# A decoder layer's feed-forward on one Trainium2 core: gate and up projections by seven block products instead of eight

## Chip, cores and metric

The kernel runs on one core of one Trainium2 chip. The metric is the device time of one execution in microseconds (us); lower is better. Only the last phase of the kernel, the feed-forward, is touched.

## What is computed

The reference is one inference step of a hybrid decoder layer on 1024 prompt rows and 8 sample rows (T = 1032 rows in the kernel). Three branches are merged into a residual stream, and a gated feed-forward ends the layer. Only this end matters here:

```python
h = x + z @ p['w_o']
f = rmsnorm(h, p['norm_ffn'])
return h + (jax.nn.silu(f @ p['w_ffn_gate']) * (f @ p['w_ffn_up'])) @ p['w_ffn_down']
```

The model width is 1024 and the hidden width 2816, all in float32.

## The kernel before, in words

Everything lies with channels on the 128 partitions and rows along the free dimension: `h` is 8 tiles of 128 x 1032. A float32 product is made of three passes of the single-pass type `float32r`: each operand is split into a high part (rounded copy) and a low part (the rest), and high x high, high x low and low x high are summed in PSUM (`triple`, lines 2295 to 2302).

The function `tail` holds the phase in question. It projects the three branches and merges them (`w_up`), applies `w_o` (8 groups of 72 matmuls), and then runs the feed-forward in FFG = 11 iterations, each on 256 of the 2816 hidden channels. One iteration takes six weight units of 128 x 1024 (512 KB each): gate, up, gate, up, and two down units. Of the normalization, the per-channel gain is folded into the input `f`; the per-row factor `rstd` is multiplied on afterwards.

In an iteration the engines do this, each in the order written out in the code:

- PE: four units of 72 matmuls each (8 input tiles, 3 passes, 3 column chunks of 344; line 2300) into two accumulators of three PSUM banks, then 16 down groups of 9 matmuls (line 2360), one for each half of the hidden channels and each of the 8 output tiles: 432 matmuls of 344 columns.
- SP loads one weight unit after another into two slots of `raw` (line 2142), each as soon as the slot's last unit has been split.
- ACT makes the high part of each unit (line 2205), the sigmoid (2210) and the high part of the activation (2215).
- POOL (GpSimd) makes the low part of each unit (2265), multiplies the gate by its sigmoid (2269) and by `rstd` (2271), and makes the low part of the activation (2275).
- DVE (VectorE) takes gate and up out of PSUM with a multiplication (2424, 2427) and adds each down group onto `h` in two instructions (2431 for two thirds, 2432 for the last third).

Iterations 1 to 10 are loops in hardware (`Fori`), iteration 0 stands apart. Before it, DVE adds `w_o`'s result to `h` (2410) and makes the low part of `f` (2412), ACT the high part (2193) and squares (2196), POOL sums the squares (2258), PE sums them over partitions with a matrix of ones (2346), ACT takes the root (2198) and DVE the reciprocal (2415).

## Time and profile before

| what | us |
|---|---|
| median of 3 runs (lowest, highest) | 2555.88 (2555.78, 2561.94) |
| the profiled execution, own time | 2562.72 |
| its span, first to last instruction | 2561.0 |
| of it from the first feed-forward matmul to the last down group | 1798.0 to 2556.7 |
| busy in the span: PE, DVE, ACT, POOL | 2387.1, 1111.7, 714.8, 655.6 |

How to read the rows below: a line L2300 is line 2300 of the kernel; names such as `tl_acc<-tl_x_hi,up_w_hi` are the output and the inputs of an instruction; PEld is PE's loading of weights, which overlaps its matmuls; the durations of matmuls overlap too, so their spacing is read from their starts.

### The profile page before, as it was taken

What the parts mean: (1) busy time and instruction counts of PE and PEld (TensorE: products, weight loads), DVE (VectorE), ACT (ScalarE), POOL (GpSimd) and SP (SyncE); (2) the same over time, 40 slices, a digit from 0 to 9 for tenths busy, and PEclk for the clock granted to TensorE, in tenths of its full rate; (3) what the DMA queues carried; (4) which work ended last, traced back from release to release, by engine and by line L of the source; (5) the groups of instructions that cost most, each with busy time, mean ns of one, the idle gap of its engine ahead of it and who ended that gap; (6) DMA issues with size and microseconds to landing.
All of it is one profiled execution on the core that took longest, in us unless ns stands there. A gap on an engine that the chain in (4) does not pass through costs nothing. (4 is left out here: it accounts for less than half of the span.)

```text
span 2561.0 us, 38074 instructions
## 1 busy us (share of the span) xinstructions
PE 2387.1 (93%) x14375; PEld 2193.7 (86%) x14375; DVE 1111.7 (43%) x2158; ACT 714.8 (28%) x1315; POOL 655.6 (26%) x395
## 2 busy tenths in 40 slices
PE   7999877989989989989967899999999999999999
PEld 7997547878889778889856566999999999999999
DVE  5476013435346474465426121663333343434434
ACT  5222011233243544554325100432211111111111
POOL 2113101112211011011004121235443434434343
PEclk9998789999999999899868999999999999999999
DMA  5324425225524131130016343642111111111112
GB/s 179 108 94 149 136 60 165 73 70 181 135 76 115 40 101 41 40 88 30 21 45 190 108 135 97 224 149 96 46 43 48 49 41 49 41 49 48 42 49 82
DMA packets 135387, 226.31 MB, mean 88 GB/s; under 512 B 30842, under 2 KB 93178, under 8 KB 134652
## 3 DMA queue, kind: packets, MB, share of 16 engines
q1 hardware_dynamic: 117596, 190.98, 24.4%
q0 software_dynamic: 5664, 21.79, 2.5%
q10 hardware_dynamic: 12000, 11.80, 1.6%
q8 instruction: 85, 1.39, 0.2%
q14 instruction: 42, 0.34, 0.1%
HBM read 176.80 MB, written 55.08 MB: 91 GB/s over the span
## 5 line engine op out<-in xcount | busy, mean ns | idle before, releaser
L1129 PE MATMUL att_facc<-h_hi,att_w_hi 128*128 128x344 f32 x960 | 338.0, 352 | 57.9 <-DVE att_zf L1309 44.9
L1129 PE MATMUL att_facc<-h_lo,att_w_hi 128*128 128x344 f32 x960 | 314.9, 328 | 0.0
L1129 PE MATMUL att_facc<-h_hi,att_w_lo 128*128 128x344 f32 x960 | 314.7, 328 | 0.0
L2300 PE MATMUL tl_acc<-tl_x_hi,up_w_hi 128*128 128x344 f32 x1248 | 265.8, 321 | 1.3 <-ACT tl_tmp L2198 1.3
L2300 PE MATMUL tl_acc<-tl_x_lo,up_w_hi 128*128 128x344 f32 x1248 | 264.9, 320 | 0.0
L2300 PE MATMUL tl_acc<-tl_x_hi,up_w_lo 128*128 128x344 f32 x1248 | 263.4, 319 | 0.0
L2265 POOL TENSOR_TENSOR up_w_lo<-up_raw,up_w_hi 128x1024 fp32r<-128x1024 f32 x64 | 153.9, 2404 | 415.2 <-ACT up_w_hi L2205 415.2
L1129 PEld LDWEIGHTS att_facc<-h_hi,att_w_hi 128*128 128x128 f32 x960 | 188.2, 196 | 72.4 <-DVE att_zf L1309 42.6
L1167 ACT ACTIVATE att_pr<-att_S,att_nmx 128x63 f32<-128x63 f32 (+8 forms) x192 | 109.8, 572 | 472.2 <-DVE att_nmx L1328 471.9
L1024 POOL TENSOR_TENSOR att_w_lo<-att_raw,att_w_hi 128x1024 fp32r<-128x1024 f32 x40 | 97.9, 2449 | 559.7 <-ACT att_w_hi L1162 559.7
L2205 ACT ACTIVATE up_w_hi<-up_raw 128x1024 fp32r<-128x1024 f32 x64 | 67.9, 1062 | 587.7 <-PE tl_acc L2300 392.7
L2300 PEld LDWEIGHTS tl_acc<-tl_x_hi,up_w_hi 128*128 128x128 f32 x1248 | 209.4, 188 | 4.4 <-DVE up_z L2432 2.5
L2300 PEld LDWEIGHTS tl_acc<-tl_x_lo,up_w_hi 128*128 128x128 f32 x1248 | 211.2, 189 | 0.0
L2300 PEld LDWEIGHTS tl_acc<-tl_x_hi,up_w_lo 128*128 128x128 f32 x1248 | 207.9, 188 | 0.0
L1129 PEld LDWEIGHTS att_facc<-h_lo,att_w_hi 128*128 128x128 f32 x960 | 188.3, 196 | 8.1 <-issue 7.7
L1309 DVE TENSOR_TENSOR att_zf<-att_facc,h_rstd 128x344 f32<-128x344 f32 x120 | 61.8, 515 | 293.3 <-PE att_facc L1129 292.9
L1129 PEld LDWEIGHTS att_facc<-h_hi,att_w_lo 128*128 128x128 f32 x960 | 187.7, 196 | 0.0
L2431 DVE TENSOR_TENSOR up_z<-tl_acc,up_z 128x688 f32<-128x688 f32 x176 | 153.9, 875 | 24.2 <-PE tl_acc L2360 4.3
L1092 PE MATMUL att_tp<-per_ident,att_pr 128*128 128x128 f32 x592 | 108.7, 298 | 15.8 <-DVE att_pr L1337 15.8
L2427 DVE TENSOR_TENSOR tl_tmp<-tl_acc,tl_tmp 128x1032 f32<-128x1032 f32 x22 | 27.1, 1233 | 220.9 <-PE tl_acc L2300 214.7
L2424 DVE TENSOR_TENSOR tl_tmp<-tl_acc,tl_tmp 128x1032 f32<-128x1032 f32 x22 | 27.1, 1232 | 211.3 <-PE tl_acc L2300 211.2
L1179 ACT ACTIVATE att_ptr<-att_tp 63x128 f32<-63x128 f32 (+4 forms) x256 | 98.1, 410 | 72.1 <-PE att_tp L1092 71.6
(382 smaller groups left out, 4689.9 us busy)
## 6 DMA issues: line engine op xcount, KB each, us to landing
up_raw<-in_w_ff SPq DMA_DIRECT2D x66, 512.0 KB, 3.6
z<-att_zf SPq DMA_DIRECT2D x120, 172.0 KB, 4.1
att_raw<-in_w_in SPq DMA_DIRECT2D x40, 512.0 KB, 4.3
tl_tmp<-z SPq DMA_DIRECT2D x24, 516.0 KB, 5.7
fr_raw<-in_w_in SPq DMA_DIRECT2D x14, 512.0 KB, 5.4
zn<-fr_x SPq DMA_DIRECT2D x10, 516.0 KB, 2.9
fr_x<-in_xT SPq DMA_DIRECT2D x8, 644.0 KB, 10.2
up_raw<-in_w_up ACTq DMA_DIRECT2D x10, 512.0 KB, 3.8
```

The source lines that it names most:

```text
L1024: pool.tensor_tensor(w_lo[:, u % 2], raw[:, u % 2], w_hi[:, u % 2].bitcast(F32), ALU.subtract).then_inc(f_lo, 1)
L1092: mm = pe.transpose(tp[tg % 2][:, (t % 4) * P:(t % 4 + 1) * P], pr[:, J % 2, t * P:(t + 1) * P], per["ident"][:])
L1129: mm = pe.matmul(facc[:, 0:CW], w[:, u % 2, k, :], h[:, k, c * CW:(c + 1) * CW], start=(x == 0), stop=(x == 23))
L1167: act.activation(pr[:, J % 2, 0:n], S[J % 2][:, 0:n], ACT.Exp, bias=nmx[:, J % 2:J % 2 + 1], accum_out=rs[:, J % 2:J % 2 + 1]).then_inc(s_ ...
L1179: act.activation(ptr[0:w, vg % 4, 0:m], tp[tg % 2][0:w, 0:m], ACT.Copy).then_inc(s_te, 1)
L1309: dve.tensor_tensor(zf[:, g % 4], facc[:, 0:CW], per["rstd"][:, c * CW:(c + 1) * CW], ALU.mult).then_inc(f_ev, 1)
L2205: act.activation(w_hi[:, u % 2], raw[:, u % 2], ACT.Copy).then_inc(whi_done, 1)
L2265: pool.tensor_tensor(w_lo[:, u % 2], raw[:, u % 2], w_hi[:, u % 2].bitcast(F32), ALU.subtract).then_inc(wlo_done, 1)
L2300: mm = pe.matmul(a[:, c, 0:CW], wt[:, s, k, :], x[:, x0, c * CW:(c + 1) * CW], start=first and n == 0, stop=last and n == 2)
L2424: dve.tensor_tensor(gj, acc[0][:, :, 0:CW], chunks(rstd), ALU.mult).then_inc(ev_done, 1)
L2427: dve.tensor_tensor(gj, acc[1][:, :, 0:CW], gj, ALU.mult).then_inc(ev_done, 1)
L2431: dve.tensor_tensor(chunks(h[:, m])[:, 0:2], acc[m % 2][:, 0:2, 0:CW], chunks(h[:, m])[:, 0:2], ALU.add).then_inc(ev_two, 1)
```

## The change

Iterations 1 to 10 are rewritten; iteration 0 keeps its products, with its rows in another order in memory. In each later iteration the two gate/up pairs are made one after the other. For a pair, the gate and up weights are a 2 x 2 block matrix (gate or up; even or odd input tiles), the input is a 2 x 2 block matrix (even or odd tiles; first or second half of the rows, 516 each). Their product is computed from seven block products (Winograd's form of Strassen's method). Each product is 4 tiles x 3 passes x 2 column chunks of 258 = 24 matmuls. Three of the seven inputs are the tiles as they are; four are sums and differences, made once (`differences`) while iteration 0 runs. Four of the seven weight blocks are sums of blocks, made for each pair (`sums` on DVE, `sums_s2` on POOL); the sum is written where the low part will stand. All seven weight blocks are then split by ACT and POOL as half units (`w_high`, `w_low`, 512 elements per partition) through a ring of four slots. Products are added up partly in PSUM, partly by DVE (`pair`); results of a pair are handled by row halves a and b.

The down product of all 11 iterations goes in three parts: output tiles 0 to 3 with the first hidden half, tiles 4 to 7 with both halves summed in PSUM, tiles 0 to 3 with the second half: 12 groups instead of 16, with the same 144 matmuls. The hardware loops are written out. `rstd` is made in two parts.

Around iteration 0 the order is this. DVE makes the first of the four sets of differences while `w_o` still runs, and each other set, with its low part (`vt_low`, 2064 elements), between two results of iteration 0; ACT makes their high parts. PE forms the row sums of squares for two thirds of the rows behind the sixth input tile of the first unit (`row_sums`, into banks of their own) and for the last third behind that unit. Down group q = 1 waits for the last up result, group q = 4 for the second half of the activation.

The diff, cut to its core. The old code, the helpers that only compute positions, and iteration 0 are left out; `c` is the number of a half unit, `n` of a pair (20 in all), `r` of a product in it. `w_low` and `sums` write the same memory, so `sums` waits as `w_high` does for the product four half units back.

```diff
+        def bank_of(n, r):
+            return (0 if n % 2 == 0 else 3, 1, 2)[(0, 1, 0, 2, 0, 2, 0)[r]]
...
+        def acc_of(n, r):
+            b = 2 * bank_of(n, r)
+            return bank[:, b:b + 2, 0:CH]
...
+        def slot_free(eng, c):
+            p = c - 4
+            if p < 0:
+                eng.wait_ge(mm_done, G_O + (7 if c < 2 else 8))
+                return
+            what, i, x, r = kind(p)
+            if what == "one":
+                eng.wait_ge(gu_mm, p + 1)
+            elif what == "pair":
+                eng.wait_ge(p_mm, NPR * x + r + 1)
+            else:
+                eng.wait_ge(d_mm, ND * i + (4, 8, 8, 12)[2 * x + r])
...
+                        if x < 2:
+                            sp.wait_ge(flo, NC0 + NC * (i - 1) - 2 + 2 * x)
+                        else:
+                            n += x // 2 - 1
+                            if x % 2 == 0:
+                                sp.wait_ge(flo, first_of(n) + 3)
+                                sp.wait_ge(s_done, sums_no(n, 5))
+                            else:
+                                sp.wait_ge(flo, first_of(n) + NPR)
                 sp.dma_start(raw[:, u % 2], src).then_inc(wr_in[u % 2], 16)
...
+            def w_high(c):
+                if c >= NC0 + NC * (FFG - 1):
+                    return
+                if not summed(act, c):
+                    slot_free(act, c)
+                    raw_in(act, c, False)
+                act.activation(fw_hi[:, c % 4], w_source(c), ACT.Copy).then_inc(fhi, 1)
...
+            def copy_p1(n):
+                act.wait_ge(p_mm, NPR * n + 1)
+                if n >= 2:
+                    act.wait_ge(pev_d, 4 * n - 4)
+                act.activation(halves(gate_up(n)[0]), acc_of(n, 0), ACT.Copy).then_inc(pev_a, 1)
+            def copy_u2(n):
+                act.wait_ge(p_mm, NPR * n + 3)
+                if n >= 2:
+                    act.wait_ge(ub_done, n - 1)
+                act.activation(halves(gate_up(n)[1]), acc_of(n, 2), ACT.Copy).then_inc(pev_a, 1)
+            def copy_p5(n):
+                act.wait_ge(p_mm, NPR * n + 4)
+                if n >= 2:
+                    act.wait_ge(alo_done, 2 + n - 1)
+                act.activation(halves(gate_up(n)[3]), acc_of(n, 3), ACT.Copy).then_inc(pev_a, 1)
+            def sigma_a(n):
+                act.wait_ge(ga_done, n + 1)
+                act.wait_ge(alo_done, 2 + n - 1)
+                act.activation(gate_up(n)[2], gate_up(n)[0], ACT.Sigmoid).then_inc(sga, 1)
+            def sigma_b(n):
+                act.wait_ge(gb_done, n + 1)
+                act.activation(gate_up(n)[1], gate_up(n)[1], ACT.Sigmoid).then_inc(sgb, 1)
+            def a_high(n):
+                i, j = n // 2 + 1, n % 2
+                act.wait_ge(ub_done, n + 1)
+                act.wait_ge(pev_d, 4 * n + 4)
+                if i > 1:
...
+                act.activation(a_hi[j], tmp[:, 2 + 2 * j], ACT.Copy).then_inc(ahi_done, 1)
+            def pair(n):
+                c = first_of(n)
+                if n % 2 == 0:
+                    copy_p1(n)
+                    w_high(c + 3)
+                w_high(c + 4)
+                sigma_a(n)
+                copy_u2(n)
+                w_high(c + 5)
+                w_high(c + 6)
+                copy_p5(n)
+                w_high(c + 7)
+                w_high(c + 8)
+                if n % 2 == 0:
+                    sigma_b(n)
+                    w_high(c + 9)
+                    copy_p1(n + 1)
+                    w_high(c + 10)
+                    a_high(n)
+                else:
+                    w_high(c + 9)
+                    sigma_b(n)
+                    w_high(c + 10)
+                    a_high(n)
...
+            def w_low(c):
+                if c >= NC0 + NC * (FFG - 1):
+                    return
+                pool.wait_ge(fhi, c + 1)
+                pool.tensor_tensor(fw_lo[:, c % 4], w_source(c), fw_hi[:, c % 4].bitcast(F32), ALU.subtract).then_inc(flo, 1)
+            def sums_s2(n):
+                if n >= 2 * (FFG - 1):
+                    return
+                c = first_of(n) + 2
+                to = fw_sum[:, c % 4]
+                slot_free(pool, c)
+                raw_in(pool, c, True)
+                pchains[0] += 1
...
+                pool.wait_ge(pch, pchains[0])
+                pool.tensor_tensor(to, to, block_of(0, 0), ALU.subtract).then_inc(ps_done, 1)
...
+            def weigh_a(n):
+                g_a, _, u_a, _ = gate_up(n)
+                pool.wait_ge(sga, n + 1)
+                pchains[0] += 1
+                pool.tensor_tensor(g_a, g_a, u_a, ALU.mult).then_inc(pch, 1)
+                pool.wait_ge(pch, pchains[0])
+                pool.tensor_tensor(g_a, g_a, rstd[:, 0:HT], ALU.mult).then_inc(wa_done, 1)
+            def weigh_b(n):
+                _, g_b, _, u_b = gate_up(n)
+                pool.wait_ge(gb_done, n + 1)
+                pool.wait_ge(sgb, n + 1)
+                pool.tensor_tensor(u_b, u_b, g_b, ALU.mult).then_inc(ub_done, 1)
+            def a_low(n):
+                j = n % 2
+                pool.wait_ge(ahi_done, 2 + n + 1)
+                pool.tensor_tensor(a_lo[j], tmp[:, 2 + 2 * j], a_hi[j].bitcast(F32), ALU.subtract).then_inc(alo_done, 1)
+            def pair(n):
+                c = first_of(n)
+                if n % 2 == 0:
+                    w_low(c + 3)
+                w_low(c + 4)
+                weigh_a(n)
+                w_low(c + 5)
+                w_low(c + 6)
+                w_low(c + 7)
+                w_low(c + 8)
+                if n % 2 == 0:
+                    weigh_b(n)
+                    w_low(c + 9)
+                    w_low(c + 10)
+                else:
+                    w_low(c + 9)
+                    weigh_b(n)
+                    w_low(c + 10)
+                a_low(n)
             pool.sem_inc(wlo_done, 1)
             for u in range(1, U_O + 1):
...
+                for c in range(3):
+                    if c == 2:
+                        sums_s2(2 * i)
+                    w_low(NC0 + NC * i + c)
...
+            def row_sums(which):
+                for x in which:
+                    mm = pe.matmul(bank[:, 6 + x % 2, 0:CW], per["ones"][:], ssum[:, x * CW:(x + 1) * CW], start=True, stop=True)
+                mm.then_inc(ss_mm, 1)
+            def first_pairs():
+                pe.wait_ge(ev_done, G_O + 7)
+                unit(0)
+                pe.wait_ge(rt_done, 1)
+                row_sums((2,))
+                pe.wait_ge(ev_done, G_O + 8)
+                unit(1)
...
+            def product(n, r):
+                c, v = first_of(n) + r, V_OF[r]
+                pe.wait_ge(flo, c + 1)
...
-                                mm = pe.matmul(acc[m % 2][:, c, 0:CW], wt[:, j, m, :], x[:, j, c * CW:(c + 1) * CW],
-                                               start=(n == 0), stop=(n == 2))
-                        mm.then_inc(mm_done, 1)
-            ff_iteration(0, True)
-            with pe.Fori(1, FFG) as i:
-                ff_iteration(i, False)
+                            pe.wait_ge(vl_lo, 1 if v < VD + 2 else 2)
+                    for x, (wt, xv) in enumerate(((fw_hi, (x_hi, xa_hi)), (fw_hi, (x_lo, xa_lo)), (fw_lo, (x_hi, xa_hi)))):
+                        for b in range(2):
+                            mm = pe.matmul(a[:, b], wt[:, c % 4, p, :], part_of(*xv, p, v)[:, b * CH:(b + 1) * CH],
+                                           start=r in (0, 1, 3) and p == 0 and x == 0,
+                                           stop=p == 3 and x == 2, skip_group_check=r not in (0, 1, 3))
+                mm.then_inc(p_mm, 1)
...
+            def pair(n):
+                i, j = n // 2 + 1, n % 2
+                if j == 0:
+                    pe.wait_ge(d_two, ND * i - 1)
+                elif i > 1:
+                    pe.wait_ge(pev_d, 8 * (i - 1))
+                product(n, 0)
+                if j == 0:
+                    pe.wait_ge(d_ev, ND * i - 1)
+                    pe.wait_ge(d_two, ND * i)
+                else:
+                    pe.wait_ge(pev_d, 4 * n - 3)
+                product(n, 1)
+                pe.wait_ge(pev_a, 3 * n + 1)
+                product(n, 2)
+                if j == 0:
+                    pe.wait_ge(d_ev, ND * i)
+                else:
+                    pe.wait_ge(pev_d, 4 * n - 1)
+                product(n, 3)
+                pe.wait_ge(pev_a, 3 * n + 2)
+                product(n, 4)
+                pe.wait_ge(pev_a, 3 * n + 3)
+                product(n, 5)
+                pe.wait_ge(pev_d, 4 * n + 2)
+                product(n, 6)
+            def down(i):
+                base = NC0 + NC * i - 4
+                for q in range(ND):
+                    m, js = q % 4 + (4 if 4 <= q < 8 else 0), ((0,), (0, 1), (1,))[q // 4]
+                    if q % 4 == 0:
+                        pe.wait_ge(flo, base + (1, 3, 4)[q // 4])
+                    if q in (0, 4):
+                        pe.wait_ge(alo_done, 2 * i + (1 if q == 0 else 2))
+                    if q < 2:
+                        if i:
+                            pe.wait_ge(pev_d, 8 * (i - 1) + (5, 7)[q])
+                        else:
+                            pe.wait_ge(gu_ev, 3 + q)
+                    else:
+                        pe.wait_ge(d_two, ND * i + q - 1)
+                    for j in js:
+                        ah, al = (a_hi[j], a_lo[j]) if i else a_one[j]
+                        c = base + (q // 4 if j == 0 else 2 if q < 8 else 3)
+                        for x, (wt, xa) in enumerate(((fw_hi, ah), (fw_hi, al), (fw_lo, ah))):
+                            for b in range(NCH):
+                                if x == 0 and b == 2 and q >= 2 and j == js[0]:
+                                    pe.wait_ge(d_ev, ND * i + q - 1)
+                                mm = pe.matmul(acc[q % 2][:, b, 0:CW], wt[:, c % 4, m % 4, :], xa[:, b * CW:(b + 1) * CW],
+                                               start=x == 0 and j == js[0], stop=x == 2 and j == js[-1])
+                    mm.then_inc(d_mm, 1)
...
+            def sums(n, r):
...
+                to = fw_sum[:, c % 4]
+                a11, a12, a21, a22 = (block_of(x, y) for x in range(2) for y in range(2))
+                slot_free(dve, c)
+                raw_in(dve, c, True)
+                if r == 2:
+                    chain(dve.tensor_tensor(to, a21, a22, ALU.add))
+                    dve.tensor_tensor(to, to, a11, ALU.subtract).then_inc(s_done, 1)
+                elif r == 3:
+                    dve.tensor_tensor(to, a21, a22, ALU.add).then_inc(s_done, 1)
+                elif r == 4:
+                    dve.tensor_tensor(to, a11, a21, ALU.subtract).then_inc(s_done, 1)
+                else:
+                    chain(dve.tensor_tensor(to, a12, a22, ALU.subtract))
+                    chain(dve.tensor_tensor(to, to, a11, ALU.add))
+                    dve.tensor_tensor(to, to, a21, ALU.subtract).then_inc(s_done, 1)
+            def scale_a(n):
+                g_a = gate_up(n)[0]
+                dve.wait_ge(pev_d, 4 * n + 1)
+                dve.tensor_tensor(g_a, g_a, rstd[:, 0:HT], ALU.mult).then_inc(ga_done, 1)
...
+            def pair(n):
+                g_a, g_b, u_a, u_b = gate_up(n)
+                sums(n, 4)
+                dve.wait_ge(p_mm, NPR * n + 2)
+                dve.wait_ge(pev_a, 3 * n + 1)
+                dve.tensor_tensor(halves(g_a), acc_of(n, 1), halves(g_a), ALU.add).then_inc(pev_d, 1)
+                scale_a(n)
+                sums(n, 5)
+                dve.wait_ge(p_mm, NPR * n + 5)
+                dve.wait_ge(pev_a, 3 * n + 3)
+                dve.tensor_tensor(halves(u_b), acc_of(n, 4), halves(u_b), ALU.add).then_inc(pev_d, 1)
+                dve.wait_ge(pev_d, 4 * n + 2)
+                chain(dve.tensor_tensor(u_b, u_b, rstd[:, HT:], ALU.mult))
+                dve.wait_ge(p_mm, NPR * n + 6)
+                dve.tensor_tensor(halves(g_b), acc_of(n, 5), halves(g_b), ALU.add).then_inc(pev_d, 1)
+                dve.wait_ge(pev_d, 4 * n + 3)
+                chain(dve.tensor_tensor(g_b, g_b, rstd[:, HT:], ALU.mult))
+                dve.tensor_tensor(u_b, u_b, g_b, ALU.mult).then_inc(gb_done, 1)
+                if n % 2 == 0:
+                    sums(n + 1, 2)
+                dve.wait_ge(p_mm, NPR * n + 7)
+                dve.wait_ge(wa_done, n + 1)
+                dve.tensor_tensor(halves(u_a), acc_of(n, 6), halves(g_a), ALU.mult).then_inc(pev_d, 1)
+                if n % 2 == 0:
+                    sums(n + 1, 3)
+            def down(i):
+                for q in range(ND):
+                    m = q % 4 + (4 if 4 <= q < 8 else 0)
+                    dve.wait_ge(d_mm, ND * i + q + 1)
+                    dve.tensor_tensor(chunks(h[:, m])[:, 0:2], acc[q % 2][:, 0:2, 0:CW], chunks(h[:, m])[:, 0:2], ALU.add).then_inc(d_two, 1)
+                    dve.tensor_tensor(h[:, m, 2 * CW:], acc[q % 2][:, 2, 0:CW], h[:, m, 2 * CW:], ALU.add).then_inc(d_ev, 1)
+                sums(2 * i, 3)
+            dve.tensor_scalar(nvec[:], per["vec"][:, V_FFN:V_FFN + KT], -1.0, None, ALU.mult).then_inc(nv_done, 1)
```

## Rows read from the trace of the kernel before

**Rows 1.** The page: busy time of the engines, and the clock in 40 slices.

```profile
span 2561.0 us, 38074 instructions
PE 2387.1 (93%) x14375; PEld 2193.7 (86%) x14375; DVE 1111.7 (43%) x2158; ACT 714.8 (28%) x1315; POOL 655.6 (26%) x395
PEclk9998789999999999899868999999999999999999
```

**Rows 2.** Busy time in stretches: two iterations of the feed-forward, columns as the first line says.

```profile
core 0: us, PE busy (x) PEld busy (x) DVE busy (x) ACT busy (x) POOL busy (x), PEclk, DMA share, GB/s
1915.30:1984.00 68.70, 68.70 (x434) 68.16 (x433) 25.68 (x36) 10.65 (x10) 28.74 (x12) 1.00 0.16 46
1984.00:2052.70 68.70, 68.70 (x434) 68.16 (x433) 25.68 (x36) 10.66 (x10) 28.77 (x12) 1.00 0.15 46
```

**Rows 3.** Timeline of PE, 344 columns: start us, us, instruction; 78 rows left out.

```profile
1759.68 0.63 PE L2300 MATMUL tl_acc<-up_x_hi,up_w_hi 128*128 128x344 f32 x3
1760.15 0.63 PE L2300 MATMUL tl_acc<-up_x_lo,up_w_hi 128*128 128x344 f32 x3
...
1797.57 0.63 PE L2300 MATMUL tl_acc<-up_x_hi,up_w_lo 128*128 128x344 f32 x3
```

**Rows 4.** Waits of the weight loads: total us, times, longest us.

```profile
PEld tl_acc L2360 <- DVE tl_tmp L2427: 3.0, 11, 0.3
PEld tl_acc L2300 <- DVE up_z L2432: 2.5, 10, 0.3
```

**Rows 5.** Timeline of PE, 256 columns, in the first phase; 21 rows left out.

```profile
229.85 0.28 PE L431 MATMUL fr_bank<-fr_hm_lo,fr_w_hi 128*128 128x256 f32 x1
...
232.47 0.28 PE L431 MATMUL fr_bank<-fr_hm_hi,fr_w_lo 128*128 128x256 f32 x1
```

**Rows 6.** Groups of instructions by line: xcount | busy us, mean ns | idle before.

```profile
L2265 POOL TENSOR_TENSOR up_w_lo<-up_raw,up_w_hi 128x1024 fp32r<-128x1024 f32 x64 | 153.9, 2404 | 415.2 <-ACT up_w_hi L2205 415.2
L637 DVE TENSOR_TENSOR cmp_hd<-cmp_lo,cmp_hi 128x504 f32<-128x504 f32 x4 | 2.7, 672 | 49.7 <-ACT cmp_lo L666 49.7
L2431 DVE TENSOR_TENSOR up_z<-tl_acc,up_z 128x688 f32<-128x688 f32 x176 | 153.9, 875 | 24.2 <-PE tl_acc L2360 4.3
L2432 DVE TENSOR_TENSOR up_z<-tl_acc,up_z 128x344 f32<-128x344 f32 x176 | 89.0, 506 | 0.0
L1179 ACT ACTIVATE att_ptr<-att_tp 128x512 f32<-128x512 f32 x88 | 51.4, 593 | 55.6 <-PE att_tp L1092 55.2
```

**Rows 7.** One line's instructions: min/median/max ns, first and last start.

```profile
L1028 POOL TENSOR_TENSOR att_q<-h_rstd,att_q x32: 718/732/1462, 379.2 to 1291.5; 128x256 fp32r<-128x256 f32 x32
```

**Rows 8.** Timeline of DVE, then of POOL: two DVE inputs in SBUF.

```profile
1651.81 1.67 DVE L2392 TENSOR_TENSOR up_z<-up_z,tl_tmp 128x1032 f32<-128x1032 f32 x1
1653.41 3.43 DVE L2381 TENSOR_TENSOR up_z<-up_z,tl_tmp 128x1032 f32<-128x1032 f32 x1
...
1649.95 2.44 POOL L2243 TENSOR_TENSOR up_x_lo<-up_z,up_x_hi 128x1032 fp32r<-128x1032 f32 x1 [7.19 <-ACT up_x_hi L2173]
1652.34 3.41 POOL L2239 TENSOR_TENSOR up_w_lo<-up_raw,up_w_hi 128x1024 fp32r<-128x1024 f32 x1
```

**Rows 9.** The same two timelines in the feed-forward: one DVE input in PSUM.

```profile
1848.40 0.88 DVE L2431 TENSOR_TENSOR up_z<-tl_acc,up_z 128x688 f32<-128x688 f32 x1 [0.19 <-PE tl_acc L2360]
...
1848.18 2.41 POOL L2265 TENSOR_TENSOR up_w_lo<-up_raw,up_w_hi 128x1024 fp32r<-128x1024 f32 x1 [4.11 <-ACT up_w_hi L2205]
```

**Rows 10.** DMA issues: xcount, KB each, median us to landing.

```profile
up_raw<-in_w_ff SPq DMA_DIRECT2D x66, 512.0 KB, 3.6
```

**Rows 11.** Timeline of PE around the row sums of squares.

```profile
1809.40 1.90 PE L2346 MATMUL tl_acc<-tl_tmp,per_ones 128*128 128x344 f32 x6
1812.60 0.71 PE L2300 MATMUL tl_acc<-tl_x_hi,up_w_hi 128*128 128x344 f32 x3 [1.30 <-ACT tl_tmp L2198]
```

**Rows 12.** Two pauses of PE (timeline), and the stretches behind them (columns of rows 2).

```profile
587.68 0.42 PE L1129 MATMUL att_facc<-h_hi,att_w_hi 128*128 128x344 f32 x1 [1.75 <-DVE att_zf L1309]
925.67 0.66 PE L1129 MATMUL att_facc<-h_hi,att_w_hi 128*128 128x344 f32 x1 [2.91 <-DVE att_zf L1309]
...
589.00:591.00 2.00, 2.00 (x15) 2.00 (x14) 0.74 (x1) 0.00 (x0) 0.00 (x0) 1.00 0.94 267
926.00:928.00 2.00, 2.00 (x8) 2.00 (x8) 1.93 (x6) 0.89 (x3) 0.00 (x0) 0.50 0.26 88
928.00:930.00 2.00, 2.00 (x16) 2.00 (x15) 1.68 (x4) 0.25 (x1) 0.00 (x0) 0.82 0.71 279
```

474 lines of the change are left out of this document (327 added, 147 removed).

## The prediction, made before the changed kernel was run

> **What bounds the kernel now.** I read the page first: PE is busy for 2387 of 2561 us, and its clock stands at full speed in all slices of the last third [rows 1]. Then the busy time in stretches, for two iterations of the feed-forward: in each, 68.70 us long, PE never rests, at clock 1.00, while DVE, ACT and POOL work 25.7, 10.7 and 28.7 us [rows 2]. So the feed-forward is as long as PE's matmuls, and the reader is to see that three engines have slack that a smarter product could spend. Then PE's spacing. 240 matmuls of 344 columns start within 1797.57 - 1759.68 = 37.89 us, 157.9 ns each [rows 3]; 432 of these make 68.2 us, and the other 0.5 us of an iteration are two waits of 0.3 at its seams [rows 4]. An iteration is thus spacing times count, and an edit gains only where it lowers count or spacing and keeps PE fed.
>
> **The change, part by part.** The baseline is the profiled execution: span 2561.0, own time 2562.7, which is 6.8 above the median 2555.9.
>
> *Products.* A pair of units costs 144 x 157.9 = 22.74 us now. After, it is 7 x 24 = 168 matmuls of 258 columns. The nearest row is 256 columns with a weight load for each matmul, as here: 22 of them in 2.62 us, 119.1 ns [rows 5]. Two columns more at (157.9 - 119.1)/88 = 0.44 ns make 120.0. Then 168 x 120.0 = 20.16 us: a product is 2.88, and a pair saves 2.58. Bounds: 107.5 ns if there were no fixed part at all (258 columns at 2.4 GHz, the granted level), 157.9 if the spacing did not depend on columns. I take 120.0, two columns from a row. The down product keeps its 144 matmuls of 344 columns, 22.74. An iteration without any wait is 2 x 20.16 + 22.74 = 63.1; with 0.3 for its seams 63.4, against 68.7: 5.3 less, 53 in ten iterations.
>
> The Trainium skill speaks against such a shape. "TensorE: Matmul & The Clock Gate" (section "Back-to-back issue gap") gives sustained spacings of loads with matmuls of about 81 ns at 128 columns and 131 at 512. Between these 258 columns would take an estimated 98 and 344 columns 109, so that 168 against 144 would lose 0.7 us per pair. The rows do not bear that out: 119.1 and 157.9 are almost proportional to the columns.
>
> *Work around the products.* What a pair newly needs is small work of 512 to 516 elements. POOL: 1024 elements take 2.40 [rows 6] and 256 take 0.73 [rows 7], so 512 take 1.28. DVE with both inputs in SBUF: 504 take 0.67 [rows 6]; I use 0.68. DVE from PSUM: between 506 for 344 and 875 for 688 [rows 6], 0.69. ACT: 0.59 [rows 6]. In total per iteration ACT has some 20 us and DVE some 36; neither is the bound by its sum.
>
> But DVE and POOL exclude each other when DVE's inputs both lie in SBUF. In [rows 8] POOL's first row ends at 1652.39; DVE's instruction issued at 1651.81 ends only at 1653.48; POOL's next, issued in between, takes 3.41 instead of 2.40 and ends at 1655.75; DVE's next ends at 1656.84, 3.43 instead of 1.2. They take strict turns. With one input in PSUM there is none of it: 0.88 and 2.41 beside each other [rows 9]. A waiting instruction hides its start, 0.11 for POOL and 0.13 for DVE (1655.75 to 1656.84 is 1.09 for 1032 elements), so a turn costs 1.17 on POOL, 0.55 on DVE and 2.3 for a whole `a_low`.
>
> An iteration has 12 sums and 8 multiplications of this kind on DVE, and 26 half-size instructions plus two `a_low` on POOL: 20 x 0.55 + 26 x 1.17 + 2 x 2.3 = 46 us of turns in 63. As a sum it fits. But most of it lies in the pairs, and the ring of four half units lets a block be summed only when the product four back has ended, three products (8.6 us) ahead of its use. So I followed both pairs with these durations, 0.06 between engines, and t = 0 at the even pair's first product.
>
> In the even pair all comes in time; the closest is the sixth product (due at 14.4): its sum ends near 11.6 after turns with `weigh_a`, ACT's copy at 12.3, POOL's low part at 13.6.
>
> In the odd pair it does not. The sixth product of the even pair ends at 17.3; DVE's add and two multiplications end near 19.8. From there to the sixth product of the odd pair, due at 34.6, these must take turns: on DVE two instructions for the sum r = 2, one each for r = 3 and 4, `scale_a`, three for r = 5; on POOL `weigh_b`, the low parts of r = 2, 3, 4 and 5, two of `weigh_a`, and `a_low` of the even pair: 8 x 0.55 + 7 x 1.17 + 2.3 = 14.9 us. ACT's copy between the last sum and the last low part adds 0.7. That is 35.4 at the least, 0.8 late. There are holes besides: DVE can scale gate a only when the second product has ended (26.0) and then stands behind `a_low` until 29.2; the sum ends at 34.9, the low part at 36.9, 2.3 late. I take 2.0 us of pause, between 0.8 and 2.3 and nearer to the chain I followed; 0 if turns cost less than I read. ACT's `copy_p5`, which the sixth product also needs, stands behind the two copies that wait for this sum, and ends at about the same time.
>
> *The down product.* Its first part needs only the even pair's activation, which is long done, so the wait that would stand at its start goes. What is late next is the second half at group q = 4, 5.7 us in: seventh product, `sigma_b`, `weigh_b`, a low part and `a_low` in POOL's order end 0.6 after it is due. I take 0.6, between 0 and 1.5. The 12 evictions of 1.38 take 16.6 us of DVE instead of 22.1, hidden under groups of 1.42 before and after: nothing.
>
> *Loads.* A load takes 3.6 from issue [rows 10]. The next gate unit is issued when the sum r = 5 is done, lands near 15.4 in the even pair, is split by 17.3 and used at 20.2: nothing, or up to the pause above once more if it is 3 us later than its row.
>
> *Iteration 0.* It keeps its 288 and 144 matmuls. The wait of 1.3 for the root [rows 11] goes, as the row sums come earlier and into free banks. Against it, DVE has 12 differences and two low parts of 2064 elements between the results, so that the last up result is some 1.1 late for the second down group. I take 0, bounds -2 to +3. Written-out loops: nothing, since [rows 3, 5] come from code written out.
>
> *Sum.* 63.4 + 2.0 + 0.6 = 66.0 against 68.7: 2.7 less, 27 in ten iterations. Own time 2562.7 - 27 = 2535.7; with the 6.8 between it and the median, **2529**. The bounds of the two pauses give 2507 to 2541.
>
> **The rivals.** 0.3% (7.7 us) is about what a measurement of this kernel can tell from no change.
>
> *All hidden.* If turns cost less, or fall better, PE never waits: 53 less, 2503. For it: POOL and DVE together have 46 us of turns in 63, and the down part takes up lateness. Against it: 14.9 + 0.7 us of work in a stretch of 14.8.
>
> *The pause takes the clock with it.* A pause of 1.75 left the clock at 1.00, one of 2.91 was followed by 2 us at 0.50 and 2 us at 0.82 [rows 12], a loss of 1.0 + 0.4 = 1.4. My pause lies between these. If each is followed by such a stretch, an iteration gains 1.3 and the whole 13: 2543, and up to the same as now with longer pauses.
>
> *Slower: turns break both pairs.* The place is the low part of r = 5 in each pair. The even pair has 0.8 to spare there; if a POOL turn of 512 elements costs 0.3 more (strided sources, which no row shows), its five turns before that point use it up, and the odd pair is 2 us later still. If PE then rests 2.9 in each pair and the clock drops after each, 2 x (2.9 + 1.4) = 8.6 is lost against 5.3 gained: +3.3 per iteration, 2589. The point from which it decides is 5.3 us lost per iteration.
>
> *Spacing bound by instructions.* If the spacing did not shrink with the columns, a pair would cost 168 x 157.9 = 26.5, 3.8 more than now: 76 more, 2632. Speaking against it: [rows 3, 5]. It is the case of the skill's page above ("TensorE: Matmul & The Clock Gate"), by whose figures it would be about 15 more.
>
> **How the numbers follow.** The forecast has 0.44, all hidden 0.22, pause with clock 0.18, turns in both pairs 0.14, spacing 0.02. The range must leave out the last two (0.16), and so reaches from the all-hidden case to the clock case with its bounds: 2500 to 2556. Faster by over 0.3%: 0.44 + 0.22 + 0.11 of the clock case = 0.77; same: its other 0.07; slower: 0.14 + 0.02 = 0.16.
>
> **What would show it.** In the changed kernel's trace: matmuls of 128x258 at about 120 ns from start to start; iterations of 66 us instead of 68.7 and PE idle once in each, before the sixth product of the odd pair, put down to POOL's low part or ACT's copy, and a little before the fifth down group; DVE's sums and multiplications at 0.7 alone and 1.8 where they wait for POOL. No idle time there means all hidden. A clock under 1.00 in these stretches means the third case; pauses in even pairs, the fourth. I am wrong if spacing is not near 120 ns, if iteration 0 grows by more than 3, or if PE waits elsewhere, for a load or in the first five products.

## The result, and the profile after

The changed kernel takes 2536.87 us (median of 5 runs, 2530.53 to 2542.19), the kernel before 2556.85 on the same chip (5 runs, 2555.78 to 2561.94). The ratio is 0.9915, 95% interval 0.9892 to 0.9939: 20 us faster, 27 were forecast. The profiled execution took 2530.53, with a span of 2528.7.

The page, busy time and clock, answering to [rows 1]; under it, from the waits of the whole kernel, the longest of PE and of its weight loads in the feed-forward (total us, times, longest us; "issue" means that the profile shows nothing that the engine waited for):

```profile
span 2528.7 us, 39013 instructions
PE 2325.0 (92%) x14855; PEld 2133.6 (84%) x14855; DVE 1310.8 (52%) x2331; ACT 802.4 (32%) x1531; POOL 795.3 (31%) x563
PEclk9998689999999989999978999999999999999999
```

```profile
PEld tl_bank L2705 <- ACT tl_tmp L2397: 13.8, 10, 1.6
PE tl_bank L2705 <- POOL up_w_lo L2516: 12.3, 11, 1.4
PEld tl_bank L2759 <- issue: 10.0, 10, 2.4
PEld tl_bank L2759 <- DVE tl_tmp L2852: 5.9, 1, 5.9
```

PE has 62 us less work, DVE, ACT and POOL together 426 us more. L2705 are the seven products, L2759 the down product, L2397 is `copy_p5`, L2516 a low part. There are three places where PE waits: once per iteration before a product (13.8 us in ten), once per iteration in the down product (10.0), and once for the last up result of iteration 0 (5.9).

Busy time in stretches, columns as in [rows 2], answering to them: one typical iteration of the feed-forward, and 10 us of iteration 0:

```profile
2174.28:2239.52 65.24, 63.52 (x482) 63.08 (x481) 42.42 (x53) 18.40 (x30) 41.54 (x29) 1.00 0.16 49
...
1840.00:1845.00 5.00, 0.93 (x3) 0.93 (x4) 4.96 (x5) 0.95 (x1) 4.00 (x3) 0.59 0.33 106
1845.00:1850.00 5.00, 5.00 (x26) 5.00 (x25) 2.65 (x5) 0.12 (x1) 2.42 (x1) 0.73 0.33 104
```

An iteration takes 65.24 us instead of 68.70, and in 63.1 of them PE's weight loads run. In iteration 0 PE stands for some 4 us of 5, and its granted clock is 0.59 in that stretch and 0.73 in the next.

Where the 32.3 us between the two profiled spans went follows from three starts on PE (first matmul of the feed-forward, first product of iteration 1, last row of the down product): 1789.77, 1867.07, 2523.70 now, 1798.04, 1869.81, 2555.99 before. The phases ahead are 8.3 shorter, iteration 0 is 5.5 longer (77.3 for 71.8), the ten other iterations are 29.6 shorter (656.6 for 686.2). The first of these is not shown to be a gain: in this and the profiles below, with the same code ahead of it, the feed-forward began between 1789.8 and 1800.5. It is compared by its stages from here on.

The timelines, a place after the other (start us, us, instruction, in brackets the idle time before it and what ended it). First PE, two rows of the even pair with 32 rows of two matmuls between them; then the odd pair of the same iteration, engine by engine; then iteration 0, DVE, two rows of POOL, and PE:

```profile
2197.49 0.40 PE L2705 MATMUL tl_bank<-tl_x_hi,up_w_hi 128*128 128x258 f32 x2
...
2205.42 0.40 PE L2705 MATMUL tl_bank<-up_x_hi,up_w_hi 128*128 128x258 f32 x2
...
2204.20 0.70 DVE L2878 TENSOR_TENSOR tl_tmp<-tl_tmp 128x516 f32<-128x516 f32 x1
2223.68 0.70 DVE L2885 TENSOR_TENSOR tl_tmp<-tl_bank,tl_tmp 128x516 f32<-128x516 f32 x1 [1.70 <-PE tl_bank L2705]
2224.41 1.80 DVE L2878 TENSOR_TENSOR tl_tmp<-tl_tmp 128x516 f32<-128x516 f32 x1
2226.13 1.78 DVE L2871 TENSOR_TENSOR up_w_sum<-up_raw 128x512 f32<-128x512 f32 x1
2227.95 1.67 DVE L2872 TENSOR_TENSOR up_w_sum<-up_w_sum,up_raw 128x512 f32<-128x512 f32 x1
2229.65 1.67 DVE L2873 TENSOR_TENSOR up_w_sum<-up_w_sum,up_raw 128x512 f32<-128x512 f32 x1
...
2223.23 2.42 POOL L2558 TENSOR_TENSOR tl_x_lo<-tl_tmp,tl_x_hi 128x1032 fp32r<-128x1032 f32 x1
2225.61 1.75 POOL L2516 TENSOR_TENSOR up_w_lo<-up_w_sum,up_w_hi 128x512 fp32r<-128x512 f32 x1
2227.31 1.76 POOL L2545 TENSOR_TENSOR tl_tmp<-tl_tmp 128x516 f32<-128x516 f32 x1
2229.14 1.63 POOL L2547 TENSOR_TENSOR tl_tmp<-tl_tmp 128x516 f32<-128x516 f32 x1
2232.07 1.27 POOL L2516 TENSOR_TENSOR up_w_lo<-up_w_sum,up_w_hi 128x512 fp32r<-128x512 f32 x1 [1.29 <-ACT up_w_hi L2369]
...
2231.36 0.64 ACT L2369 ACTIVATE up_w_hi<-up_w_sum 128x512 fp32r<-128x512 f32 x1 [3.99 <-DVE up_w_sum L2873]
...
2232.41 0.58 ACT L2397 ACTIVATE tl_tmp<-tl_bank 128x516 f32<-128x516 f32 x1
...
2233.45 0.30 PEld L2705 LDWEIGHTS tl_bank<-tl_x_hi,up_w_hi 128*128 128x128 f32 x2 [1.36 <-ACT tl_tmp L2397]
2245.63 0.45 PEld L2759 LDWEIGHTS tl_bank<-tl_x_hi,up_w_hi 128*128 128x128 f32 x3 [0.77 <-issue]
...
1834.85 1.88 DVE L2831 SCALAR_TENSOR_TENSOR tl_tmp<-up_z,tl_nvec,tl_tmp 128x516 f32<-128x516 f32 x1 [2.27 <-ACT tl_tmp L2345]
1836.64 2.89 DVE L2833 SCALAR_TENSOR_TENSOR tl_tmp<-up_z,per_vec,tl_tmp 128x516 f32<-128x516 f32 x1
1839.45 1.75 DVE L2836 SCALAR_TENSOR_TENSOR tl_tmp<-up_z,per_vec,tl_tmp 128x516 f32<-128x516 f32 x1
1841.24 1.64 DVE L2837 SCALAR_TENSOR_TENSOR tl_tmp<-up_z,per_vec,tl_tmp 128x516 f32<-128x516 f32 x1
1842.80 1.22 DVE L2852 TENSOR_TENSOR tl_tmp<-tl_bank,tl_tmp 128x1032 f32<-128x1032 f32 x1
...
1836.24 2.73 POOL L2535 TENSOR_TENSOR tl_tmp<-tl_tmp 128x1032 f32<-128x1032 f32 x1
1838.94 5.06 POOL L2516 TENSOR_TENSOR up_w_lo<-up_raw,up_w_hi 128x512 fp32r<-128x512 f32 x3
...
1844.07 1.23 PE L2759 MATMUL tl_bank<-up_x_hi,up_w_hi 128*128 128x344 f32 x3 [5.66 <-DVE tl_tmp L2852]
```

The reader is to see four things. 66 matmuls start within 7.93 us: 120.2 ns each. `scale_a` (L2878) takes 0.70 in the even pair and 1.80 in the odd one, where POOL's `a_low` (L2558) runs beside it; after it DVE and POOL step one by one, each DVE instruction ending about when POOL's next has begun, until the sum is done at 2231.32. The low part of that sum ends at 2233.34, `copy_p5` at 2232.99, and PE goes on at 2233.45, 1.36 late. And in iteration 0 the four differences (L2831 to L2837) take 8 us ahead of the last up result (L2852), in turns with POOL's second multiplication (L2535) and three low parts.

### The profile page after: what moved, and what is told of

Read it like the earlier page. It is cut to its first block and busy times, and to the rows that moved or that the text cites. A ratio compares the mean times of both kernels' runs of the same rounds, so it can differ in the third digit from the quotient of the medians.

```text
span 2528.7 us, 39013 instructions
## 1 busy us (share of the span) xinstructions
PE 2325.0 (92%) x14855; PEld 2133.6 (84%) x14855; DVE 1310.8 (52%) x2331; ACT 802.4 (32%) x1531; POOL 795.3 (31%) x563
## 5 line engine op out<-in xcount | busy, mean ns | idle before, releaser
L2516 POOL TENSOR_TENSOR up_w_lo<-up_raw,up_w_hi 128x512 fp32r<-128x512 f32 x112 | 157.3, 1415 | 145.6 <-ACT up_w_hi L2369 145.6
L2910 DVE TENSOR_TENSOR up_z<-tl_bank,up_z 128x688 f32<-128x688 f32 x132 | 115.5, 875 | 96.9 <-PE tl_bank L2759 87.9
L2516 POOL TENSOR_TENSOR up_w_lo<-up_w_sum,up_w_hi 128x512 fp32r<-128x512 f32 x80 | 113.1, 1420 | 53.4 <-ACT up_w_hi L2369 53.4
L2369 ACT ACTIVATE up_w_hi<-up_raw 128x512 fp32r<-128x512 f32 x112 | 67.8, 623 | 194.1 <-PE tl_bank L2759 128.8
L2705 PE MATMUL tl_bank<-up_x_lo,up_w_hi 128*128 128x258 f32 x640 | 128.9, 283 | 0.0
L2705 PE MATMUL tl_bank<-up_x_hi,up_w_lo 128*128 128x258 f32 x640 | 128.9, 283 | 0.0
L2705 PE MATMUL tl_bank<-up_x_hi,up_w_hi 128*128 128x258 f32 x640 | 128.6, 282 | 0.0
L1179 ACT ACTIVATE att_ptr<-att_tp 63x128 f32<-63x128 f32 (+4 forms) x256 | 98.2, 410 | 64.9 <-PE att_tp L1092 64.5
L2759 PE MATMUL tl_bank<-tl_x_hi,up_w_hi 128*128 128x344 f32 x480 | 102.6, 322 | 7.4 <-issue 7.4
L2705 PE MATMUL tl_bank<-tl_x_hi,up_w_hi 128*128 128x258 f32 x480 | 97.8, 285 | 12.3 <-POOL up_w_lo L2516 12.3
L1328 DVE TENSOR_REDUCE att_nmx<-att_S 128x1 f32<-128x63 f32 (+8 forms) x192 | 104.9, 547 | 6.6
```

Source lines behind the costliest of these rows:

```text
L1179: act.activation(ptr[0:w, vg % 4, 0:m], tp[tg % 2][0:w, 0:m], ACT.Copy).then_inc(s_te, 1)
L1328: dve.tensor_reduce(nmx[:, J % 2:J % 2 + 1], x[:, 0:n], AX, ALU.max, negate=True).then_inc(s_max, 1)
L2369: act.activation(fw_hi[:, c % 4], w_source(c), ACT.Copy).then_inc(fhi, 1)
L2516: pool.tensor_tensor(fw_lo[:, c % 4], w_source(c), fw_hi[:, c % 4].bitcast(F32), ALU.subtract).then_inc(flo, 1)
L2705: mm = pe.matmul(a[:, b], wt[:, c % 4, p, :], part_of(*xv, p, v)[:, b * CH:(b + 1) * CH], start=r in (0, 1, 3) and p == 0 and x == 0, stop ...
L2759: mm = pe.matmul(acc[q % 2][:, b, 0:CW], wt[:, c % 4, m % 4, :], xa[:, b * CW:(b + 1) * CW], start=x == 0 and j == js[0], stop=x == 2 and ...
```

## The experiments

The theory: PE's waits in the products and in the down product come of DVE and POOL taking turns, that in iteration 0 of the same turns in front of the last up result. The rivals: ACT's order, loads or ring slots, and that hidden work is behind it. All the runs in one table, stages by the same three starts as above; "product" and "down" are the typical idle time of the weight loads before the odd pair's sixth product and before down group 4. The runs come from several chips, on which the kernel before had medians of 2556.85 to 2560.83, so it is the stages that are compared.

| run | iteration 0 | ten iterations | product | down | time |
|---|---|---|---|---|---|
| changed kernel | 77.3 | 656.6 | 1.36 | 0.77 | 2536.87 |
| differences_later | 72.2 | 655.5 | as above | as above | 2532.19, one run |
| alow_later | 77.3 | 646.6 | 0 | up to 1.44 | 2527.58, ratio 0.9871 (0.9851 to 0.9891) |
| copy_first | 77.8 | 658.8 | 1.37 | as above | 2537.86, one run |
| wait_inside | 77.4 | 646.4 | as above | 0 | 2531.07, one run |
| two_part_down | 77.3 | 644.8 | as above | 0 | 2525.70, one run |
| one_more_pool | 77.9 | 657.6 | 1.72 | under 0.5 | 2537.96, one run |
| three_moves | 71.6 | 634.9 | 0 | 0 | 2506.33, ratio 0.9793 (0.9773 to 0.9813) |
| four_moves | 71.6 | 631.0 | 0 | 0 | 2502.73, ratio 0.9784 (0.9766 to 0.9802) |
| two_part_moved | 77.9 | 630.7 | 0 | 0 | 2514.44, ratio 0.9815 (0.9797 to 0.9833) |

**differences_later.**

```diff
-            differences(3)
             up_one(1)
...
+                for q in range(ND):
+                    if i == 0 and q == 7:
+                        dve.wait_ge(t_done, 4)
+                    if i == 0 and q == 5:
+                        differences(3, lambda: group(5))
+                    else:
+                        group(q)
```

Two of the four instructions follow the eviction of group 4, two that of group 5 (the second argument of `differences`).

> The last set of differences goes on DVE from ahead of the last up result of iteration 0 into the down groups 4 to 6 of that iteration. Theory (iteration 0 grew because these four instructions, in turns with POOL, stand ahead of the up result): POOL's two multiplications take 2.4 each again, the up result ends near 1.6 us after the second down group is due instead of 5.66, and the half clock behind it (about 2 us lost) goes: iteration 0 some 6 us shorter, the span 6 shorter, the ten other iterations unchanged at 65.2. Rival (POOL's and ACT's chain of gate, sigmoid and two multiplications is what is late): the wait stays over 4 us and the span moves by less than 2.

Timeline of this kernel: POOL's two multiplications, one of the differences, and PE's second down group:

```profile
1841.70 2.41 POOL L2533 TENSOR_TENSOR tl_tmp<-tl_tmp 128x1032 f32<-128x1032 f32 x1 [1.16 <-ACT tl_tmp L2375]
1844.19 2.40 POOL L2535 TENSOR_TENSOR tl_tmp<-tl_tmp 128x1032 f32<-128x1032 f32 x1
...
1857.12 0.74 DVE L2831 SCALAR_TENSOR_TENSOR tl_tmp<-up_z,tl_nvec,tl_tmp 128x516 f32<-128x516 f32 x1
...
1847.99 0.75 PE L2759 MATMUL tl_bank<-up_x_hi,up_w_hi 128*128 128x344 f32 x3 [1.65 <-DVE tl_tmp L2854]
```

The wait falls from 5.66 to 1.65, and iteration 0 is 5.1 shorter, not quite the 6 expected; in the down product a difference takes 0.74 and nobody waits for them. The span, 2530.4, is no shorter, as the feed-forward began 7.9 us later; from its start to the last row it is 6.3 shorter. The granted clock of 1845 to 1850 is 1.00 there. The 1.65 that stay are the chain of gate, sigmoid and POOL's two multiplications, the second of which ends at 1846.59, just ahead of the up result (DVE, 1846.70).

**alow_later.**

```diff
                 w_low(c + 6)
+                if n % 2 == 1:
+                    a_low(n - 1)
                 w_low(c + 7)
...
                     weigh_b(n)
                     w_low(c + 10)
-                a_low(n)
+                    a_low(n)
```

> On POOL the low part of the even pair's activation goes from ahead of the odd pair's fifth low part to behind its seventh; DVE's and ACT's orders stay. Theory (turns between DVE and POOL make the sum r = 5 late, the 2.42 us instruction of POOL most of all): gate a's scaling and the sum's first instruction of the odd pair fall from 1.8 to about 0.7, the sum ends 2 to 4 us sooner, the pause of 1.35 before the sixth product of the odd pair goes in all ten iterations, 13 us in all, iterations near 63.9. Rival (the sum waits for its ring slot or its data, or ACT's order sets the pause): pause and iterations (65.2) as they are.

Timeline of DVE in an odd pair, and of the weight loads at down group 4:

```profile
2223.83 0.88 DVE L2880 TENSOR_TENSOR tl_tmp<-tl_tmp 128x516 f32<-128x516 f32 x1
2224.63 0.68 DVE L2873 TENSOR_TENSOR up_w_sum<-up_raw 128x512 f32<-128x512 f32 x1
...
2235.44 1.86 DVE L2898 TENSOR_TENSOR tl_tmp<-tl_tmp 128x516 f32<-128x516 f32 x1
2237.34 1.67 DVE L2899 TENSOR_TENSOR tl_tmp<-tl_tmp 128x516 f32<-128x516 f32 x1
...
2244.80 0.46 PEld L2761 LDWEIGHTS tl_bank<-tl_x_hi,up_w_hi 128*128 128x128 f32 x3 [1.44 <-issue]
```

The pause before the sixth product is gone in all ten iterations, though ACT's and DVE's orders are the same: one instruction of POOL, which only has to be done by the down product, made it. But 10.0 us came of it and not 13, and 3.4 of these fell in iteration 2 alone, in which the changed kernel had a late load and lost its clock (last section): 64.95 us instead of 68.39. The typical iterations took 64.1 to 65.0 and not 63.9, for the turns moved on. POOL's low parts of the down weights now stand beside gate b's multiplications (1.86 and 1.67; in the changed kernel 1.34 and 0.69), so that in the iterations of 65.0 us `sigma_b` starts 42.1 us in, as before, although the products are 1.3 ahead, and the down product's pause grew to up to 1.44.

**copy_first.**

```diff
+                copy_p5(n)
                 w_high(c + 5)
                 w_high(c + 6)
-                copy_p5(n)
```

> On ACT the copy of the fourth product goes ahead of the two high parts that wait for the sum r = 5. Rival (the pause is ACT's order: the copy stands behind the high parts): the pause of 1.35 goes, 13 us. Theory (the sum itself is late by the turns, and POOL's low part of it ends 0.35 behind the copy): the pause stays within 0.3 us of 1.35 and changes its releaser to POOL's low part; the span within 3 us of the changed kernel's but for the phases ahead of the feed-forward.

Timeline of the odd pair:

```profile
2302.32 0.60 ACT L2397 ACTIVATE tl_tmp<-tl_bank 128x516 f32<-128x516 f32 x1 [2.08 <-PE tl_bank L2705]
2304.95 1.27 POOL L2516 TENSOR_TENSOR up_w_lo<-up_w_sum,up_w_hi 128x512 fp32r<-128x512 f32 x1 [1.29 <-ACT up_w_hi L2369]
2306.36 0.48 PE L2705 MATMUL tl_bank<-tl_x_hi,up_w_hi 128*128 128x258 f32 x2 [1.19 <-POOL up_w_lo L2516]
```

The copy is done 3 us early and PE waits just as long (its own idle time is 1.18 in the changed kernel), now for the low part that ends at 2306.22. In two of the ten iterations, 5 and 6, the weight loads' pause was longer, 2.05 and 1.69; why is open. ACT's order is not the cause, although in the changed kernel the profile names the copy as what ended the weight loads' wait. It had named the low part for the matmuls' wait, and that alone is enough.

**wait_inside.**

```diff
+                        if q == 4 and j == 1:
+                            pe.wait_ge(flo, base + 3)
+                            pe.wait_ge(alo_done, 2 * i + 2)
                         ah, al = (a_hi[j], a_lo[j]) if i else a_one[j]
```

Ahead of group 4 only the wait for the first half's weights is left (`flo` up to `base + 2`); the wait for `alo_done` ahead of a group stands at q = 0 alone.

> In down group 4 the wait for the second half of the activation and for its weights goes from ahead of the group to between its two halves, 1.42 us later on PE. Theory (the second half's low part is 0.77 us late, nothing else): the pause before group 4 goes in all ten iterations, 7.7 us, and with it the one stretch at half clock near 1983 (about 1.6): iterations 64.4, 8 to 9 us in all. Rival (PE waits there for the accumulator or for the load of the second weight unit): the pause moves inside the group or stays, under 3 us in all.

The pause is gone but for 0.70 in iteration 1, now between the group's halves; typical iterations took 64.5, and the ten 10.2 us less in all, a little over the expectation, with no stretch at half clock (3.9 of it in iteration 2, 64.47 instead of 68.39). What was late at group 4 is the second half's low part.

**two_part_down.** `ND` is 16; the groups are tiles 0 to 7 with the first half, then 4 to 7 and 0 to 3 with the second:

```diff
-                    m, js = q % 4 + (4 if 4 <= q < 8 else 0), ((0,), (0, 1), (1,))[q // 4]
+                    m, js = q % 4 + (4 if 4 <= q < 12 else 0), ((0,), (0,), (1,), (1,))[q // 4]
```

> The down product of the changed kernel is put back to two parts of 8 groups each (16 groups of 9 matmuls, both halves added up on DVE), all else as in the changed kernel. Theory (the middle part of the three brings the need for the second half forward from 11.4 to 5.7 us, and the half is 0.77 us late there; the four evictions that it saves were hidden anyway): the pause in the down product goes, iterations 65.2 fall to 64.4 to 64.7, 5 to 9 us in all, and a stretch at half clock there can't occur. Rival (the four evictions saved, 5.5 us of DVE, keep the next pair's sums in time): the pause goes, but the pause before the sixth product grows or new ones come, iterations 65.2 or more.

All waits of PE's weight loads in its products and down product that last over 0.3 us:

```profile
PEld tl_bank L2705 <- ACT tl_tmp L2397: 13.5, 10, 1.4
...
PEld tl_bank L2759 <- DVE tl_tmp L2852: 6.0, 1, 6.0
```

Typical iterations took 64.5, and the ten 11.8 us less, more than expected: 3.9 of it in iteration 2, which keeps its clock here although its load was as late, and 1.9 in iteration 1. Here the three-part down product costs time, since it needs the second half 5.7 us sooner.

**one_more_pool.**

```diff
                 w_low(c + 4)
+                if n % 2 == 1:
+                    pchains[0] += 1
+                    pool.tensor_tensor(tmp[:, 1, 0:512], rstd[:, 0:512], rstd[:, 512:1024], ALU.mult).then_inc(pch, 1)
                 weigh_a(n)
```

> POOL gets one more instruction of 512 elements in each odd pair, a product of two parts of rstd into an unused buffer, between the fifth low part and gate a's weighing; nobody waits for it. Theory (strict turns: one instruction of DVE goes between two of POOL): the last instruction of the sum r = 5 stands behind four instructions of POOL as before, only which four changes, so the sum ends where it did (within 0.3); one POOL instruction, 1.3 us, is left behind it and takes up the gap in front of the sixth low part, so the pause grows by some 0.5 us per iteration, 5 in all. Rival (the two engines share by time, so that more work of POOL slows DVE by as much): the sum ends 1.3 to 1.8 us later and the pause grows by as much, 13 to 18 us in all.

Timeline of an odd pair:

```profile
2230.78 0.70 DVE L2888 TENSOR_TENSOR tl_tmp<-tl_bank,tl_tmp 128x516 f32<-128x516 f32 x1 [1.71 <-PE tl_bank L2708]
2236.74 1.67 DVE L2876 TENSOR_TENSOR up_w_sum<-up_w_sum,up_raw 128x512 f32<-128x512 f32 x1
...
2234.42 1.74 POOL L2567 TENSOR_TENSOR tl_tmp<-tl_tmp 128x512 f32<-128x512 f32 x1
2239.53 1.26 POOL L2516 TENSOR_TENSOR up_w_lo<-up_w_sum,up_w_hi 128x512 fp32r<-128x512 f32 x1
...
2240.91 0.30 PEld L2708 LDWEIGHTS tl_bank<-tl_x_hi,up_w_hi 128*128 128x128 f32 x2 [1.72 <-ACT tl_tmp L2397]
```

From the add of gate a to the sum's end it is 2238.41 - 2230.78 = 7.63 us, with one POOL instruction less 2231.32 - 2223.68 = 7.64. So it is strict turns and not shared time: DVE waits for as many POOL instructions as it has instructions of its own, however many more POOL has. The low part now follows without a gap, and the pause grew by 0.36, not 0.5. Where I missed is the sum: iterations stayed at 65.3, as the down product's pause shrank by about as much.

**three_moves and four_moves.** The first joins differences_later, alow_later and wait_inside; the second changes POOL's order in the odd pair besides:

```diff
-                    w_low(c + 9)
                     weigh_b(n)
-                    w_low(c + 10)
+                    w_low(c + 9)
                     a_low(n)
+                    w_low(c + 10)
```

> The three moves together: the last differences into down groups 4 to 6 of iteration 0, the even pair's low part behind the odd pair's seventh, the wait for the second half inside down group 4. Theory: the gains add up, iteration 0 from 77.3 to 71.9 to 72.2, iterations from 65.2 to 63.4 to 63.7, since the wait inside gives 1.42 us where 1.2 to 1.44 was left after the second move: feed-forward 22 to 25 us shorter than that of the changed kernel, median 2510 to 2516. Rival (the pauses only hide a next limit, the loads or ACT): iterations stay over 64.3 and new pauses stand at other products.

> As with the three moves, and POOL weighs gate b of the odd pair ahead of the low part of the third down chunk and makes the activation's low part ahead of that of the fourth. Theory (after the second move the turns went to the multiplications of gate b, which now stand 1.7 to 1.9 us beside these low parts): the second half's low part ends some 1 to 1.5 us sooner, no wait is left in group 4, iterations at 63.2 to 63.5, up to 3 us less than three moves in all, 2508 to 2514. Rival (the second half is set by PE's seventh product and ACT alone): as three moves within 1 us.

Busy time in stretches of four_moves, one iteration:

```profile
1928.07:1991.17 63.10, 63.10 (x483) 63.10 (x482) 40.20 (x53) 18.63 (x31) 41.70 (x28) 1.00 0.16 51
```

The gains add up, and to more than I expected: 5.7 us in iteration 0 and 21.7 in the ten others with three moves, 25.6 with four. Both medians came out below the range that I gave. With four, PE rests in none of the iterations but for 0.5 us in iteration 1; nothing else comes up behind the pauses. What the fourth move took away is not what I expected of it: with three, no pause was left in group 4, but in seven of ten iterations one of 0.36 to 0.39 in group 2, where PE waited for DVE to empty the accumulator behind gate b's late multiplications. The version with four beats both kernels: 2502.73, 2.2% below before. Between three and four the intervals overlap; that the fourth brings 0.4 us per iteration is read from the stages alone.

**two_part_moved.** two_part_down with POOL's order of four moves, without the move of the differences.

> The down product in two parts as before the change, with POOL's order of four moves (the even pair's low part behind the seventh low part, gate b weighed early), without the move of the differences. Theory (the middle part in PSUM saves only hidden work): no wait before the sixth product nor in the down product, iterations at 63.1 to 63.4 as with three parts, iteration 0 at 77.3, median 2508 to 2514. Rival (evictions of 1.39 under groups of 1.42 leave DVE late for the next pair, so three parts are worth something once the turns are gone): small waits for the accumulator at the seams or in the pairs, iterations 63.6 or more, 5 us or more in all.

Busy time in stretches, one iteration:

```profile
1934.00:1997.10 63.10, 63.10 (x482) 63.10 (x481) 45.67 (x61) 18.51 (x30) 41.15 (x28) 1.00 0.16 51
```

The same 63.10 with 16 evictions: DVE works 5.5 us more and nobody waits. The median, 2514.44, lies just above what I expected, as iteration 0 took 77.9. The middle part in PSUM, with turns or without, brings nothing.

## Why the prediction was right, and where it was off

- *Products.* Predicted 120.0 ns and 63.1 us for an iteration without waits; measured 120.2 and, in four_moves, 63.10. The rule of the Trainium skill, "TensorE: Matmul & The Clock Gate" (section "Back-to-back issue gap"), by which I estimated 98 ns for 258 columns, does not describe these loads and matmuls; the measurement decides.
- *Turns.* Predicted 1.17 + 0.55 = 1.72 us for one instruction of each engine; DVE's starts lie 1.72, 1.82 and 1.70 apart. (By [rows 8] POOL's share is nearer 1.15, as 2.40 less 2.27 is 0.13 and not 0.11; that changes nothing.) The Trainium skill states the mechanism in "SBUF — State Buffer" (section "SBUF: two separate sides"): one lock, held for a whole instruction, the other blocks. The trace agrees (1.80 against 0.70); that the other side then goes next each time is shown by these starts and by one_more_pool.
- *The odd pair's sixth product.* Place, cause and both releasers as predicted. The size was taken too large: 2.0, measured 1.36. It was due 34.6 us after the even pair's first product, as predicted; the low part ended at 35.85 instead of 36.9. Of the 1.05 between, 0.5 is `scale_a`, done at 28.7 and not at 29.2; the other half are the three turns behind it, 5.1 us and not 5.7.
- *Group q = 4.* Predicted 0.6, measured 0.77 in a typical iteration, and 10.0 in ten, as it was 2.36 in iteration 2 and 1.25 in iteration 7, behind late loads (last section).
- *Evictions and even pair.* Nothing, as predicted; the even pair's sixth product waited once, in iteration 1. Yet I priced the three-part down product as a whole at nothing but that 0.6. Two runs show what it is: no gain, and the wait.
- *Loads and written-out loops.* Both were taken as nothing. In iteration 2 one load took 5.6 us instead of 3.6, and with the lost clock behind it that iteration took 68.4 instead of 65.2. The prediction looked only at the spacing of matmuls in code written out, not at what such code may do to the loads.
- *Iteration 0.* This step failed: "I take 0, bounds -2 to +3"; it was +5.5, and the prediction itself names growth by more than 3 as a sign that it is wrong. I had the last up result "some 1.1 late", with the differences at DVE's own pace. They alternate with POOL's weighing and low parts, 8 us for the four instead of 3, and stand in DVE's order ahead of that result. I had counted the turns in the iterations and not here. Without them the result was 1.65 late. Part of the 5.5 is the clock behind the wait, 0.59 and 0.73 in two stretches of 5 us; differences_later kept it at 1.00.
- *The sum.* 27 forecast, 2.7 for each of ten iterations; measured 2.96 for each (29.6), less 5.5 in iteration 0: 24 in the feed-forward, 20 between the medians. That it came so near is in part luck, for errors cancel: in ten iterations the sixth product's pause cost 6 us less than forecast and the down product's 4 more, and iteration 0 lost 5.5.
- *Rivals.* "All hidden" is what the four moves made of the kernel, 631.0 for ten iterations; as it stood, it was no case. Of the clock case: a pause of 1.36 never took the clock. No pause came up in even pairs beyond iteration 1.

## What to carry to other kernels

A smarter product pays by the matmul time that it saves, and its small work on other engines costs nothing until it meets an order written by hand: follow the latest chain through the turns of DVE and POOL, instruction by instruction, in the seams and the first iteration as well. What made the costliest pause of the iterations here was one instruction that is not urgent and stood ahead of an urgent one. Saving work on an engine with slack was worth nothing here, and it moved a need forward.

## What was not expected of the hardware

Whether a pause of PE takes the clock isn't told by its length alone. In iteration 1 or 2 of six runs the second down unit landed late (ACT waited 3.6 to 4.1 us for it, 2.2 in a typical iteration); in the four of them in which the wait for it stands ahead of group 4, that group was late with it. After 2.04 us without weight loads (differences_later) and 2.31 (copy_first) the granted clock stayed at 1.00; after 2.21 (one_more_pool) and 2.36 (changed kernel) it fell, with 0.50 in the stretch from 1985 to 1987 of the changed kernel and less than 1.00 in the 2 us on either side. And in copy_first itself, which had kept its clock after 2.31, it fell behind the pause of 2.05 that ended at 2173.70:

```profile
2174.00:2176.00 2.00, 2.00 (x13) 2.00 (x12) 0.14 (x1) 0.81 (x2) 1.38 (x2) 0.58 0.19 78
```

What tells them apart is open.

On the late load the trace says more. First the load in question in the changed kernel, issued at 1970.61 (median us to landing last); then one of the two queues that the profile marks as instruction queues, from 1800 to 2500 (packets, MB, share):

```profile
up_raw<-in_w_ff SPq DMA_DIRECT2D x1, 512.0 KB, 5.6
...
q8 instruction: 40, 0.66, 0.4%
```

Both queues together moved 52 packets there, and 8 in the same stretch of the kernel before, whose iterations are loops. Of 58 loads of the changed kernel from 1860 on, the 39 that no instruction packet overlapped took 3.4 to 3.7 us; the 19 that one overlapped took 3.5 to 5.6, this one the longest. So the late loads go with instruction packets, of which the written-out loops have more. That writing out the loops is the cause is not shown, as no run keeps them in hardware.
